# Weight tiles held in TensorE in plain fp32, the tokens moving, in a decoder layer on eight cores

### Which function is being tuned?

```python
D_MODEL, SEQ, DEC_BATCH, D_FF, IN_DIM, WINDOW = 2048, 256, 8, 5632, 4608, 128
xn = rms_norm(hp, norm_pre_mix[l])
q, k, v, gb, gc, hc = split_proj(xn @ w_in[l])            # 2048 x 4608
a = swa_prompt(q, k, v, attn_sinks[l], bias_band, mask_band)
u = gc * hc
u_ext = jnp.pad(u, ((0, 0), (CONV_WIDTH - 1, 0), (0, 0)))
c = gb * causal_conv(u_ext, conv_w[l], L)
mix = jnp.concatenate([a, c], axis=-1) @ w_out[l]         # 2048 x 2048
hp = hp + rms_norm(mix, norm_post_mix[l])
...
hp = hp + rms_norm(swiglu(rms_norm(hp, norm_pre_ffn[l]), w_gate[l], w_up[l], w_down[l]),
                   norm_post_ffn[l])                      # 2048 x 5632 twice, 5632 x 2048
...
# the decode tokens go through the same layer against their own key, value and conv caches
def swiglu(x, wg, wu, wd):
    return (jax.nn.silu(x @ wg) * (x @ wu)) @ wd
```

### Which lines change?

The roles in TensorE are exchanged. The weights are stored as 128 output channels by all rows of a projection, and each 128x128 tile of them is held while the tokens move: 33 columns of them, 161 for keys and values (the 128 tokens ahead of the core's own as well), 35 for two of the three convolution inputs. Operands are plain fp32: there is no high and low half of anything, no `w_hi`, `w_lo` and no fold, and results come out with channels on the partitions, one block of 128 channels at a time in four PSUM banks that take turns. The norm's factor is applied to the operand before the projection, not after it. The ring has 14 places of 1 MB.

```diff
-F32R = mybir.dt.float32r
+WORKERS = 8
+OWN = SEQ // WORKERS
+NS = CORES // WORKERS
+PREV = WINDOW
+W = OWN + NS
+T = PREV + W
+TC = HALO + W
+SLOT = KT * P
+B_Q = 0
+B_KV = B_Q + AT
+B_CONV = B_KV + 2 * KVT
+B_OUT = B_CONV + TAPS * CT
+B_FF = B_OUT + MT
+B_DOWN = B_FF + 2 * FT
+BLOCKS = B_DOWN + MT
+WHOLE = B_DOWN
+CUTS = [0, KT, 2 * KT, FT]
+RING = 14
+ACC = 4
...
-        raw, _ = place("raw", [P, RAW, CHUNK], e)
-        w_lo, e = place("w_lo", [P, RAW, CHUNK], e, F32R)
-        w_hi, e = place("w_hi", [P, HI, CHUNK], e, F32R)
+        ring, e = place("ring", [P, RING, SLOT], e)
...
+                    if c >= RING:
+                        sp.wait_ge(chunk_used, c - RING + 1)
+                    if c < WHOLE:
+                        sp.dma_start(ring[:, c % RING], weights[c]).then_inc(landed[c % RING], 16)
+                    elif c < CHUNKS - 1:
+                        m, i = divmod(c - WHOLE, DOWN_PARTS)
+                        n = (CUTS[i + 1] - CUTS[i]) * P
+                        sp.dma_start(ring[:, c % RING, 0:n], w_down[m][:, CUTS[i] * P:CUTS[i + 1] * P]).then_inc(landed[c % RING], 16)
...
-                    nc.scalar.activation(w_hi[:, c % HI], raw[:, c % RAW], ACT.Copy).then_inc(hi_ready, 1)
...
-                    nc.vector.tensor_tensor(w_lo[:, c % RAW], raw[:, c % RAW], w_hi[:, c % HI].bitcast(F32),
-                                            ALU.subtract).then_inc(lo_ready, 1)
...
+            def multiply(b, k, last, weight, moving, n):
+                return nc.tensor.matmul(acc(b, n), weight, moving, start=k == 0, stop=k == last)
+            def operand_of(b, k):
+                if b < B_KV:
+                    return x_n[:, k, PREV:T], W
+                if b < B_CONV:
+                    return x_n[:, k, :], T
+                if b < B_OUT:
+                    return (x_n[:, k, PREV:T], W) if (b - B_CONV) % TAPS == 2 else (x_n[:, k, PREV - HALO:T], TC)
+                return (mix if b < B_FF else xf)[:, k, :], W
...
+                for b in range(B_DOWN):
+                    bank_free(b)
+                    pe.wait_ge(landed[b % RING], 16 * (b // RING + 1))
...
+                    for k in range(KT):
...
+                        moving, n = operand_of(b, k)
+                        mm = multiply(b, k, KT - 1, ring[:, b % RING, k * P:k * P + P], moving, n)
+                    mm.then_inc(chunk_used, 1)
...
+                    if b == B_FF - 1:
+                        pe.wait_ge(sq_ready, MT)
+                        sum_squares(MIX_SUM, MT - 1, 1, False, True).then_inc(sums_done, 1)
+                        for i in range(4):
+                            pe.wait_ge(hp_sq, i + 1)
+                            mm = sum_squares(HP_SUM, QUARTER * i, QUARTER, i == 0, i == 3)
+                        mm.then_inc(sums_done, 1)
...
+                            mm = multiply(b, k, FT - 1, ring[:, c % RING, at:at + P], h[:, k, :], W)
...
+                for part in parts:
+                    nc.vector.tensor_tensor(xf[:, part], hg[:, part], each(inv[:], QUARTER), ALU.mult).then_inc(xf_ready, 1)
+                for i in range(FT):
+                    done(dve, B_FF + 2 * i)
...
+                    nc.vector.tensor_tensor(gated[:, i % 2], acc(B_FF + 2 * i, W), sig[:, i % 2], ALU.mult).then_inc(gated_ready, 1)
...
+                    nc.vector.tensor_tensor(h[:, i], acc(B_FF + 2 * i + 1, W), gated[:, i % 2], ALU.mult).then_inc(h_ready, 1)
```

More of the change, by code:

```diff
@@ L12 @@
-from contextlib import ExitStack
+from contextlib import ExitStack, nullcontext
 import concourse.bass as bass
@@ L23 @@
 CORES = 8
+WORKERS = 8
+STEP = CORES // WORKERS
 P = 128
@@ L53, with build_program @@
 CT = CONV // P
[L54 to L83, removed]
+AT = HEADS * HEAD // P
+KVT = KV // P
+MT = D // P
+SLOT = KT * P
[8 more added lines that the diff above has]
+CUTS = [0, KT, 2 * KT, FT]
+DOWN_PARTS = len(CUTS) - 1
+CHUNKS = WHOLE + MT * DOWN_PARTS
+LAST_CUTS = [2 * KT, 2 * KT + 8, FT]
+RING = 14
+ACC = 4
 V_PRE_MIX, V_POST_MIX, V_PRE_FFN, V_POST_FFN, V_CONV = 0, KT, 2 * KT, 3 * KT, 4 * KT
 NVEC = V_CONV + TAPS * CT
-K_IDENT, K_FLIP, K_FOLD, K_FOLDQ = 0, P, 2 * P, 2 * P + T
-K_VEC = K_FOLDQ + W
+K_IDENT, K_FLIP, K_VEC = 0, P, 2 * P
 NCONST = K_VEC + NVEC
[L91 to L100, removed]
+UW = HALO + OWN + TAPS * NS
+UN = UW - HALO
+QUARTER = KT // 4
+def build_program(nc, x_own, x_prev, weights, w_down, cache_k, cache_v, state, rel_bias, sinks, sinks_dec,
+                  key_mask, constants, onehot, y_t, kv_t, u_rows, k_cache, v_cache, bias_rows):
     with ExitStack() as ctx:
@@ new lines, in build_program @@
+        inv, e = place("inv", [P, W], e)
+        mix, e = place("mix", [P, KT, W], e)
+        kc, e = place("kc", [P, NS, KV], e)
+        vc, e = place("vc", [P, NS, KV], e)
+        kd, e = place("kd", [P, KVT, NS, DKEYS], e)
+        q_rev, e = place("q_rev", [P, AT, OWN], e)
+        q_dec, e = place("q_dec", [P, AT, NS], e)
+        kv_sb, e = place("kv_sb", [P, 2 * KVT, T], e)
+        v_prev, e = place("v_prev", [P, KV], e)
+        v_own, e = place("v_own", [OWN, KV], e)
+        v_new, e = place("v_new", [1, NS, KV], e)
@@ L145, in build_program @@
[L145 to L155, removed]
@@ new lines, in build_program @@
+        u, e = place("u", [P, CT, UW], e)
+        u_last, e = place("u_last", [P, CT, UW - OWN], e)
+        conv_c, e = place("conv_c", [P, 2, TC], e)
+        conv_acc, e = place("conv_acc", [P, UN], e)
+        squares, _ = place("squares", [P, D], e)
+        og, e = place("og", [P, MT, W], e)
+        sq, e = place("sq", [P, MT, W], e)
+        hp, e = place("hp", [P, MT, W], e)
+        hg, e = place("hg", [P, MT, W], e)
+        xf, e = place("xf", [P, MT, W], e)
+        sig, e = place("sig", [P, 2, W], e)
@@ new lines, in build_program @@
+        gated, e = place("gated", [P, 2, W], e)
+        early = e
+        x_n, e = place("x_n", [P, KT, T], early)
+        own_rows, e = place("own_rows", [W, D], e)
+        own_n, e = place("own_n", [W, D], e)
+        prev_rows, rows_end = place("prev_rows", [P, D], e)
+        after_x = early + KT * T * 4
+        s, e = place("s", [P, NT, KEYS], after_x)
+        p_prev, e = place("p_prev", [P, NT, P], e)
+        p_own, e = place("p_own", [OWN, NT, P], e)
+        sd, soft_end = place("sd", [GROUP, NS, KVH, DKEYS], e)
@@ L205, in build_program @@
+        h, _ = place("h", [P, FT, W], early)
+        y_out, _ = place("y_out", [P, MT, W], after_x)
+        ps = ctx.enter_context(nc.psum_tensor("ps", [P, 8, 512], F32))
         vec = const[:, K_VEC:K_VEC + NVEC]
         ident, flip = const[:, K_IDENT:K_IDENT + P], const[:, K_FLIP:K_FLIP + P]
-        fold_plain = const[:, K_FOLD:K_FOLD + W]
-        fold_all, fold_new, fold_q = folds[:, 0:T], folds[:, HALO:T], folds[:, T:T + W]
-        raw_landed = [sem(f"raw_landed{i}") for i in range(RAW)]
@@ L212, in build_program @@
-        piece_landed = [sem(f"piece_landed{i}") for i in range(len(PIECES))]
-        hi_ready, lo_ready, chunk_used = sem("hi_ready"), sem("lo_ready"), sem("chunk_used")
-        z_ready, fold_done = sem("z_ready"), sem("fold_done")
+        landed = [sem(f"landed{i}") for i in range(RING)]
+        piece_landed = [sem(f"piece_landed{i}") for i in range(len(LAST_CUTS) - 1)]
+        chunk_used = sem("chunk_used")
         own_in, prev_in, const_in = sem("own_in"), sem("prev_in"), sem("const_in")
@@ L268, in each, with acc, quad, last_chunk @@
             return ap.unsqueeze(1).broadcast_to([ap.shape[0], k, ap.shape[1]])
[L270 to L276, removed]
-        def pieces(c):
-            return [(i, slice(at, at + n)) for i, (chunk, at, n) in enumerate(PIECES) if chunk == c]
-        def last(b):
-            return FIRST[b + 1] - 1
-        def lag(b):
-            return SOON if b == B_OUT - 1 or B_OUT <= b < B_FF else LAG
-        OWN_T, PREV_T = (3, 4), (5, 6)
-        Q_BANK, KNEW_BANK, ROWS_BANK, PREV_BANK = (3, 4), 5, 6, 7
-        KC_BANK, CONV_BANK, REL_BANK, DUP_BANK = 3, 3, 7, 2
-        PT_BANK, PTO_BANK, PDT_BANK, PV_BANK, PVD_BANK = 4, 5, 6, 7, 6
-        MIX_SUM_BANK, HP_SUM_BANK, Y_SUM_BANK = 6, 7, 7
-        LAST_BANKS = (4, 5)
+        def acc(b, n):
+            return ps[:, b % ACC, 0:n]
+        def quad(bank, n):
+            return ps[:, bank, 0:QUARTER * n].rearrange("p (k n) -> p k n", n=n)
+        def last_chunk(b):
+            return b if b < B_DOWN else WHOLE + DOWN_PARTS * (b - B_DOWN + 1) - 1
+        def done(engine, b):
+            engine.wait_ge(chunk_used, last_chunk(b) + 1)
+        def working(engine):
+            return engine.If(engine.partition_id() % STEP == 0) if STEP > 1 else nullcontext()
+        REL_BANK, BD_BANK, KC_BANK = 4, (5, 6), 7
+        V_BANK, VO_BANK, VN_BANK = 4, 5, 6
+        S_BANK, SD_BANK = 4, 4
+        PP_BANK, PO_BANK, PV_BANK, PD_BANK, PDO_BANK, PVD_BANK = 4, 6, 4, 6, 7, 6
+        MIX_SUM, HP_SUM, Y_SUM = 4, 5, 6
```

(235 more changed lines are left out.)

1090 lines of the change are left out of this document (419 added, 671 removed).

### What did one profiled run look like?

The page is one execution under the profiler, slowest core; times in us unless marked ns, Lnnn a source line. Parts: engine busy times, 40 slices in busy tenths (PEclk is TensorE's granted clock), DMA queues, the critical chain, the costliest instruction groups (busy, mean ns, idle before and its releaser), DMA issues.

```text
span 599.5 us, 5492 instructions; the slowest of 8 cores (594.0 to 599.5 us)
## 1 busy us (share of the span) xinstructions
PE 472.1 (79%) x2084; PEld 354.1 (59%) x2084; DVE 453.5 (76%) x322; ACT 397.4 (66%) x328; POOL 71.3 (12%) x69
## 2 busy tenths in 40 slices
PE   1599999799699799977777776777787767777795
PEld 1367767687568687655555554555565545554573
DVE  2488687868697879977777777777677777777794
ACT  4486667656685689766666666676666676666774
POOL 4015120732500000001010010100101100000000
PEclk9899997889999779999999999999899999999997
DMA  8999999999999999999999999999999999999991
GB/s 244 339 334 337 330 320 341 323 345 342 340 336 341 341 333 338 341 345 343 342 337 343 338 343 340 344 339 341 323 350 339 345 342 335 335 344 340 328 283 42
DMA packets 31034, 196.11 MB, mean 327 GB/s; under 512 B 3787, under 2 KB 4539, under 8 KB 8188
## 3 DMA queue, kind: packets, MB, share of 16 engines
q1 hardware_dynamic: 30144, 194.57, 96.2%
q0 software_dynamic: 720, 0.99, 0.8%
q10 hardware_dynamic: 144, 0.21, 0.1%
HBM read 195.38 MB, written 0.63 MB: 327 GB/s over the span
## 4 chain that ended last, share of the span: by engine, by line
DMA 47%; PE 24%; DVE 15%; ACT 7%; issue 2%; SPq 2%; POOL 1%; DVEq 0%; ACTq 0%; POOLq 0%
DMA raw<-in_weights 47%; PE ps L595 16%; DVE w_lo L847 13%; ACT w_hi L437 6%; PE ps L607 2%; PE ps L616 2%; PE ps L623 2%; SPq L312 2%; POOL conv_tap L402 0%; POOL conv_acc L403 0%; DVE prev_gain L897 0%; POOL conv_acc L400 0%; PE ps L716 0%; PE ps L718 0%; PE ps L760 0%
## 5 line engine op out<-in xcount | busy, mean ns | idle before, releaser
L847 DVE TENSOR_TENSOR w_lo<-raw,w_hi 128x2048 fp32r<-128x2048 f32 x177 | 403.8, 2294 | 110.2 <-ACT w_hi L437 109.7
L437 ACT ACTIVATE w_hi<-raw 128x2048 fp32r<-128x2048 f32 x177 | 335.6, 1910 | 132.5 <-DMA raw<-in_weights 120.3
L595 PE MATMUL ps<-w_hi,ffn_op 128*128 128x512 f32 x352 | 150.1, 426 | 56.6 <-DVE w_lo L847 52.3
L595 PE MATMUL ps<-w_lo,ffn_op 128*128 128x512 f32 x352 | 141.8, 403 | 0.0
L595 PEld LDWEIGHTS ps<-w_hi,ffn_op 128*128 128x128 f32 x352 | 68.1, 194 | 93.9 <-DVE w_lo L847 52.0
L595 PE MATMUL ps<-w_hi,h_op 128*128 128x512 f32 x177 | 75.2, 425 | 32.3 <-DVE w_lo L847 30.2
L595 PE MATMUL ps<-w_hi,x_op 128*128 128x512 f32 x144 | 63.1, 438 | 20.8 <-DVE w_lo L847 20.8
L595 PEld LDWEIGHTS ps<-w_lo,ffn_op 128*128 128x128 f32 x352 | 68.4, 194 | 12.9
L595 PE MATMUL ps<-w_lo,h_op 128*128 128x512 f32 x177 | 70.5, 399 | 0.0
L595 PEld LDWEIGHTS ps<-w_hi,h_op 128*128 128x128 f32 x177 | 33.7, 191 | 55.2 <-DVE w_lo L847 37.9
L595 PE MATMUL ps<-w_lo,x_op 128*128 128x512 f32 x144 | 60.7, 421 | 0.0
(11 more groups left out here) (187 smaller groups left out, 290.6 us busy)
## 6 DMA issues: line engine op xcount, KB each, us to landing
raw<-in_weights SPq DMA_DIRECT2D x177, 1024.0 KB, 27.2
raw<-in_weights SPq DMA_DIRECT2D x27, 256.0 KB, 11.9
prev_rows<-in_x_prev SPq DMA_DIRECT2D x1, 1024.0 KB, 17.0
bias<-bias_rows POOLq DMA_DIRECT2D x4, 80.0 KB, 8.5
own_rows<-in_x_own SPq DMA_DIRECT2D x1, 288.0 KB
out_y_t<-y_out SPq DMA_DIRECT2D x2, 132.0 KB, 1.8
raw<-in_weights SPq DMA_DIRECT2D x2, 128.0 KB, 11.0
const<-in_constants ACTq DMA_DIRECT2D x1, 206.0 KB, 4.9
```

The lines of the kernel that those rows point to most:

```text
L437: nc.scalar.activation(w_hi[:, c % HI], raw[:, c % RAW], ACT.Copy).then_inc(hi_ready, 1)
L595: mm = nc.tensor.matmul(out, op[:, QT * q + j, :], weight, start=q == j == i == 0, stop=q == n - 1 and cols.stop == CHUNK and i == 1)
L847: nc.vector.tensor_tensor(w_lo[:, c % RAW], raw[:, c % RAW], w_hi[:, c % HI].bitcast(F32), ALU.subtract).then_inc(lo_ready, 1)
```

### How long did it take before?

| | before |
|---|---|
| timed executions, median (range), us | 609.55 (608.78 to 609.93) |
| profiled execution, span of the slowest core, us | 599.5 |
| span of the eight cores, us | 594.0 to 599.5 |
| TensorE matmul busy | 472.1 us (79%) |
| VectorE busy | 453.5 us (76%) |
| ScalarE busy | 397.4 us (66%) |
| read from HBM by this core | 195.38 MB |
| TensorE's mean granted clock, this core | 0.956 |

### Faster or slower?

The kernel now needs 113.6% more time.

The changed kernel takes 1303.37 us (1303.15 to 1303.40 over 4 executions); before took 609.64 us beside it. The ratio is 2.136, with a 95% interval of 2.131 to 2.141. The direction was as forecast; the time lies 33 us above the range of 1,130 to 1,270 us.

The account below looks back on a forecast made before the run. TensorE at half clock was to bound the kernel: 1,119 us of tiles, less 10 for fewer columns, plus 30 for key and value tiles and smaller terms, gave 1,219, lowered to 1,210 us; range 1,130 to 1,270, slower 97%.

Parts of the forecast that it names:

- The stream bounds the kernel before, so little is to be won: Weight queue: 194.57 MB keep the 16 engines busy 96.2% of the span before; at most the span's ends can be won.
- A plain fp32 tile makes two records: TensorE: each of 2,944 plain fp32 128x128 weight tiles is recorded as two matmuls, as in the fold of before.
- The clock falls to 1.2 GHz in a run of nothing but narrow products, and stays: TensorE clock: seen going from 1.00 to 0.50 in the fold's longest unbroken run; expected to stay at 1.2 GHz.
- 0.38 us a tile at half clock: TensorE weight tiles: 2,944 x 0.38 = 1,119 us at 1.2 GHz, priced from the fold's products before.
- Fewer columns than were timed, so a little less: Weight tiles: about 10 us off, because 33 columns move where the timed products had 35.
- The smaller terms: Sums of squares 18 us, transposes and attention 15, start 14, norms 15, last norm and store 8, outside the span 10.
- A full clock would still be slower, about 650 us: TensorE at 2.4 GHz: 0.20 us a tile, 589 us for 2,944 tiles, about 650 us for the kernel.

### Why the direction was right and the time too low

The main cause of the 2.14 times: the change turned 1 MB of weights from something TensorE streams past a held operand into 16 tiles that it has to load, each twice because they are plain fp32. The trace has 5,888 such load-and-product records, 0.213 us apart at half clock, 1246 of the span's 1301 us. Before, the page lists 2 x (352 + 177 + 144 + 64) = 1,474 records of 512 columns for the same weights, and the stream set the end. Its groups of the high half, each of which has one of the low half beside it, and the start times (the first number) of three neighbours at full clock, 0.233 us apart:

```profile
L595 PE MATMUL ps<-w_hi,ffn_op 128*128 128x512 f32 x352 | 150.1, 426 | 56.6 <-DVE w_lo L847 52.3
L595 PE MATMUL ps<-w_hi,h_op 128*128 128x512 f32 x177 | 75.2, 425 | 32.3 <-DVE w_lo L847 30.2
L595 PE MATMUL ps<-w_hi,x_op 128*128 128x512 f32 x144 | 63.1, 438 | 20.8 <-DVE w_lo L847 20.8
L595 PE MATMUL ps<-w_hi,mix_op 128*128 128x512 f32 x64 | 26.5, 413 | 6.6 <-DVE w_lo L847 3.8
```

```profile
204.02 0.40 PE L595 MATMUL ps<-w_hi,ffn_op 128*128 128x512 f32 x1
204.26 0.39 PE L595 MATMUL ps<-w_lo,ffn_op 128*128 128x512 f32 x1
204.49 0.40 PE L595 MATMUL ps<-w_hi,ffn_op 128*128 128x512 f32 x1
```

Runs show the two factors, the clock and the number of records. With the tokens moved three times in every product (99 columns for 33) the granted clock went to 0.99 and the kernel took 717.3 us, 586 us less. With the tiles taken in fp32r, one record each, the clock still at 0.50, it took 706.9 us; the same kernel with plain fp32 products took 1312.4 us. What in a record sets its 0.213 us is not shown: it isn't the columns, as 66 cost no more than 33, and the weight load is the likely rest, but no run changed the size of the held tile.

Point by point:

- **The stream bounds the kernel before, so little is to be won.** Right. VectorE had about 395 us less work and ScalarE 361 us less, and the time rose.
- **A plain fp32 tile makes two records.** Right: 5,888 for 2,944 tiles.
- **The clock falls to 1.2 GHz in a run of nothing but narrow products, and stays.** Right but for a few us near 168, and shown from both sides: 33 columns 0.52 to 0.54 on average, twice the columns 0.55 to 0.56, three times 0.99. It wasn't uninterrupted work, plain fp32 or the eight cores together: the kernel with the columns moved three times had all three. The Trainium skill, page "TensorE: Matmul & The Clock Gate", section "What's actually happening", says that the gate goes by how busy TensorE has been lately. By the busy share that the profile counts, the trace doesn't agree: TensorE is 99% busy and at 0.50.
- **0.38 us a tile at half clock.** Here the prediction failed. The term was 1,119 us, less 10 for the narrower columns and plus 30 for the keys and values, 1,139 in all; the tiles took 1246.2, 107 us more. The 0.38 came from one group of eight records between 89.53 and 91.06 us of the trace before, taken as a group at half clock. The clock (the column before the last two) fell inside it:

```profile
89.00:90.00 1.00, 1.00 (x10) 0.72 (x7) 0.36 (x1) 0.79 (x1) 0.00 (x0) 0.89 0.95 344
90.00:91.00 1.00, 1.00 (x6) 1.00 (x7) 0.38 (x2) 1.00 (x1) 0.00 (x0) 0.50 1.04 320
```

Of the eight spacings from its first record to the record behind it, the first two are 0.13 and 0.12 us and the other six 0.213, so the group is a mean of two paces. In steady half clock a record takes 0.213 us and a tile two of them, 0.426 us. The prediction's two prices didn't fit each other either: 0.38 isn't twice 0.20.
- **Fewer columns than were timed, so a little less.** Wrong in kind: with 33 or 66 columns the 2,816 records of gate and up took 600.9 and 601.0 us at the same clock. Columns beside the loads are free up to 66 at half clock. Not at 161: there a record took 0.268 us.
- **The smaller terms.** The 96 records of the sums of squares took 26.5 us, not 18; at 0.213 us each they would be 20, and the rest is that they come in short groups whose ends overlap the products behind them. The start, attention, transposes, norms and the end together were put at 52 us; what is left for them is 1301.1 - 1246.2 - 26.5 = 28.4. Between span and timed execution there were 2.3 us, not the 10 of before. Together: 107.2 + 8.5 - 23.6 - 7.7 = 84.4 us above the sum of 1,219, and 1,219 + 84.4 is the measured 1303.4. The smaller terms lie 23 us too high between them, which made the miss smaller; that is luck. The prediction had also rounded its sum down to 1,210.
- **A full clock would still be slower, about 650 us.** The sense was right as far as the runs go, the size low. No run had the full clock with 33 columns; with the clock at 0.99 (and 99 columns) the kernel took 717.3 us. The price was off here too. 0.20 us a tile came from a group of eight records that took 0.81 us, but its first two start only 0.03 us apart and the others 0.112. In a long run at full clock every record takes 0.112 us, with 33 columns as with 99, and a tile 0.22; for 2,944 tiles the difference is some 68 us (an estimate from these spacings).

### What carries over to other kernels?

Count the tiles that TensorE must hold, and how often each is loaded, before exchanging the roles of weights and tokens: with few tokens, holding the tokens and streaming the weights in wide products needs a fraction of the instructions, even when the weights have to be split for it. Price such a product from a stretch in which the clock stands still over the whole group, and read the clock of that stretch at the finest grain there is. If few columns move, ask which clock the rest of the kernel will leave TensorE: at the lower one a record took 0.213 us instead of 0.112 here.

### What did the runs show of the hardware that was not expected?

- More columns can make a kernel much faster: three times the columns in every product, 1303.4 to 717.3 us, because the granted clock went from 0.52-0.54 to 0.99.
- A held tile of 128x128 in fp32r costs as much for its one record (34 columns) as one of the two records in plain fp32 (33, 34 or 66 columns), 0.213 us at half clock. Holding fp32r tiles is therefore half the price of holding fp32 ones there, and no less.
- In plain fp32 the columns beside a held tile were free up to 66 at half clock (0.213 us a record) and up to 99 at full clock (0.112 us with 33 and with 99). With 161 columns a record took 0.268 and 0.136 us.
- The granted clock is filled in as 1.00 until its first recorded change: one core had 1.000 for a whole span at the pace (470 records in 100 us) that another core had at 0.50. The Trainium skill, same page, section "Seeing it yourself", warns not to trust single records of the clock. Here the recorded changes fit the pace (0.112 us a record at 1.00, 0.213 at 0.50), and what misleads is the value filled in where there is no record. The distance between records is the check.
